# A fused attention and recurrence block: other banks for the sums of scores with x, an earlier split of x's second slab, and values copied ahead of a table load

**Trace summary.** How to read it: one execution, slowest core, us unless ns; L and a number is a source line. 1 busy time by engine, 2 the same in 40 slices (tenths; PEclk the granted TensorE clock), 3 DMA queues, 4 the chain that set the end, 5 groups by cost and what they waited for, 6 DMA issues and landing times.

```text
span 202.2 us, 3120 instructions; the slowest of 8 cores (198.8 to 202.2 us)
## 1 busy us (share of the span) xinstructions
PE 190.4 (94%) x1270; PEld 128.0 (63%) x1270; DVE 94.7 (47%) x181; ACT 70.3 (35%) x117; POOL 45.6 (23%) x72
## 2 busy tenths in 40 slices
PE   6899999989999999999949999999999999999990
PEld 6688886358736888858839998663333333566650
DVE  3665901698979999999954012060101100100015
ACT  2227453665377651245294234041111110140000
POOL 7400599404304999200000000013000000000000
PEclk9999999999999999999996999999999999999999
DMA  6999999999999999999999999999999999999201
GB/s 141 259 319 312 344 332 367 269 355 344 342 345 340 345 337 356 313 299 328 332 316 326 331 340 329 339 342 342 344 352 347 358 339 345 321 301 355 102 0 52
DMA packets 9454, 61.98 MB, mean 306 GB/s; under 512 B 1184, under 2 KB 1440, under 8 KB 2272
## 3 DMA queue, kind: packets, MB, share of 16 engines
q1 hardware_dynamic: 9296, 61.66, 91.6%
q10 hardware_dynamic: 144, 0.13, 0.2%
HBM read 61.52 MB, written 0.26 MB: 305 GB/s over the span
## 4 chain that ended last, share of the span: by engine, by line
PE 66%; DVE 22%; ACT 4%; issue 3%; DMA 3%; DVEq 0%; ACTq 0%
PE ps L550 19%; PE ps L702 13%; PE ps L453 5%; DVE score L1165 5%; PE ps L454 5%; PE ps L455 5%; DVE top L1163 5%; DVE ring_lo L1033 4%; PE ps L530 4%; PE ps L531 4%; PE ps L524 3%; DMA first_raw<-in_first 3%; ACT w_hi L806 2%; PE ps L639 2%; DVE acc L1118 1%
## 5 line engine op out<-in xcount | busy, mean ns | idle before, releaser
L550 PE MATMUL ps<-ring,x1T 128*64 128x512 f32 (+1 forms) x120 | 23.8, 538 | 0.1
L1252 DVE TENSOR_TENSOR h_n<-ps,silu_n 64x512 f32<-64x512 f32 (+1 forms) x6 | 3.9, 650 | 37.2 <-ACT silu_n L1000 37.2
L550 PE MATMUL ps<-more,x1T 128*64 128x512 f32 x72 | 16.6, 596 | 0.0
L550 PEld LDWEIGHTS ps<-ring,x1T 128*64 128x64 f32 x120 | 8.3, 137 | 13.0 <-issue 11.4
L1033 DVE TENSOR_TENSOR ring_lo<-ring,w_hi 128x2048 fp32r<-128x2048 f32 x6 | 13.7, 2286 | 4.8 <-ACT w_hi L806 4.7
L1000 ACT ACTIVATE silu_n<-ps 64x512 f32<-64x512 f32 (+1 forms) x6 | 3.3, 553 | 34.8 <-PE ps L550 34.8
L550 PE MATMUL ps<-ring,xo 128*64 128x512 f32 x64 | 14.2, 595 | 0.0
L1222 DVE BATCH_NORM_STATS2 stats<-ps 128x6 f32<-128x256 f32 x4 | 1.7, 432 | 25.8 <-PE ps L702 25.8
L453 PE MATMUL ps<-xT_hi,w_hi 128*128 128x512 f32 x32 | 12.9, 402 | 0.9 <-DVE ring_lo L1033 0.9
L1355 POOL TENSOR_TENSOR x<-x1n,norms 128x512 f32<-128x512 f32 x1 | 1.3, 1273 | 53.9 <-DVE x1n L1237 53.9
L453 PE MATMUL ps<-w_hi,xT_hi 128*128 128x512 f32 x32 | 12.7, 396 | 0.0
(11 more groups left out here) (189 smaller groups left out, 372.5 us busy)
## 6 DMA issues: line engine op xcount, KB each, us to landing
ring<-in_w_in SPq DMA_DIRECT2D x14, 1024.0 KB, 29.4
ring<-in_w_ffn SPq DMA_DIRECT2D x13, 1024.0 KB, 18.8
more<-in_w_ffn SPq DMA_DIRECT2D x9, 1024.0 KB, 14.8
more<-in_w_down SPq DMA_DIRECT2D x6, 1024.0 KB, 29.6
ring<-in_w_down SPq DMA_DIRECT2D x5, 1024.0 KB, 23.1
ring<-in_w_out SPq DMA_DIRECT2D x4, 1024.0 KB, 23.9
first_raw<-in_first SPq DMA_DIRECT2D x4, 512.0 KB, 7.6
first_raw<-in_first SPq DMA_DIRECT2D x2, 1024.0 KB, 13.8
```

What stands on the lines that cost most here:

```text
L550: last = mm(ps[OWN * half:OWN * (half + 1), o_bank, 0:cols], stationary, raw(n)[:, (2 * kk + half) * cols:(2 * kk + half + 1) * cols], sta ...
```

**Starting point.**

- time, median of 3 runs: 203.52 us (203.35 to 204.09)
- span of the profiled execution, slowest of 8 cores: 202.2 us (the cores: 198.8 to 202.2)
- TensorE busy: 190.4 us, 94% of the span
- VectorE busy: 94.7 us, 47%
- ScalarE busy: 70.3 us, 35%
- TensorE on the chain of work that ended last: 66% of the span
- read from HBM: 61.52 MB, 305 GB/s over the span

**Computes.**

```python
proj = x @ w_in[l]
dq, dk, dv, iq, ik, iw, hq, hf, hi, hg = jnp.split(proj, pts, axis=-1)
a = _dsa_attention(...)     # logits = q k - slopes * dist, masked to the top keys
                            # p = softmax(logits);  a = p @ v
o = _hgrn2(...)             # o = sum over earlier tokens of score * i,  i = x @ w_in[:, hi columns]
r = rms_norm(o) * hg_norm_g[l] * silu(hg)
x = _layer_norm(ALPHA * x + concat(a, r) @ w_out[l])
x = _layer_norm(ALPHA * x + (silu(x @ w_gate[l]) * (x @ w_up[l])) @ w_down[l])
```

**Patch.** The `y` units move from banks 1, 0, 1, 0 to banks 4, 5, 4, 0, and their waits follow: the first two wait for VectorE to have read the logits of banks 4 and 5, the third for the first `y` unit to be copied out, the fourth for the last values. On ScalarE `split_hi(6)` goes from among the copies of the values to right behind `split_hi(5)`, and the four copies of the values go ahead of the table load. On VectorE `split_lo(6)` goes from behind the normalizations to ahead of them.

```diff
+Y_BANK = (4, 5, 4, 0)
...
             kind = UNITS[j][2]
-            return IK_BANK if kind == "ik" else DV_BANK[OF_KIND[kind].index(j)] if kind == "dv" else j % 2
+            at = OF_KIND[kind].index(j)
+            return IK_BANK if kind == "ik" else DV_BANK[at] if kind == "dv" else Y_BANK[at] if kind == "y" else j % 2
...
-                if kind == "y":
-                    pe.wait_ge(unit_out, (OF_KIND["dv"][0], OF_KIND["dv"][3], j - 2, j - 2)[OF_KIND["y"].index(j)] + 1)
+                if kind == "y" and OF_KIND["y"].index(j) < 2:
+
+                    pe.wait_ge(masked, OF_KIND["y"].index(j) + 1)
+                elif kind == "y":
+
+                    pe.wait_ge(unit_out, (OF_KIND["y"][0], OF_KIND["dv"][3])[u] + 1)
                 elif j >= 2:
...
-                            last = three(ps[:, j % 2, 256 * part:256 * part + 256], hi[:, c], lo[:, c],
+                            last = three(ps[:, unit_bank(j), 256 * part:256 * part + 256], hi[:, c], lo[:, c],
                                          AT_hi[:, i, :], AT_lo[:, i, :], i == 0, i == TILES - 1)
...
             split_hi(5)
+            split_hi(6)
             act.wait_ge(mask_ready, 2)
             cp(gone[OWN:P, :], gone[0:OWN, :]).then_inc(mask_spread, 1)
             exps(0)
             exps(1)
             exps(2)
             exps(3)
+            for i in range(4):
+                out_of(dv[i])
             load_table(ACT.Sqrt)
-            for i in range(3):
-                out_of(dv[i])
-            split_hi(6)
-            out_of(dv[3])
             for i in range(4):
                 out_of(y[i])
...
+            split_lo(6)
             for g in range(PAIRS):
                 dve.wait_ge(exp_done, g + 1)
                 V.reciprocal(rinv[:, g:g + 1], rsum[:, g:g + 1]).then_inc(rinv_done, 1)
                 dve.wait_ge(rinv_done, g + 1)
                 V.tensor_scalar(probs[:, g, :], probs[:, g, :], rinv[:, g:g + 1], None, ALU.mult).then_inc(normed, 1)
-            split_lo(6)
```

**After the run.** Slower: a run takes 2.2% more time than it did.

The changed kernel takes 208.23 us (median of 4 runs, 207.95 to 209.17) against 203.44 us for the kernel before on the same chip (203.20 to 204.09): 1.022 times as long, 95% interval 1.0186 to 1.0255. So it is slower beyond the noise; whether by more than 2% the interval leaves open.

A forecast was written before the change was run, and what follows sets the result against it. TensorE was taken as the limit up to 101.66 us and as full from 150 to 190 us. 203.5 + 3.6 (later first sum) + 0.6 (lower clock) = 207.7 us, between 206.3 and 209.3 in 8 of 10 cases; slower 0.93.

The forecast's parts named there:

- The split cannot begin before the value products end, and holds the mask: Early split of x's second slab on ScalarE: waits for the last value products, about 102.05 us, with the mask copy behind.
- The chain from there: split, mask copy, four biases, first maximum, hand-overs; the first sum 3.6 us later: From 102.1 us: 1.93, 0.63, 2.73, 0.69 and about 0.2 us; first sum at 108.3 instead of 104.69.
- About 0.6 us more of low clock, an estimate: After TensorE's longer idle before the first sum, over 6 us: the clock costs an estimated 0.6 us more than before.
- The later ScalarE steps do not delay the third sum: Exponentials, values, table load under the first two sums: about 7 us from first maximum to emptied bank, just not delaying it.
- A delay or a gain should reach the end nearly whole, as TensorE is busy 40 of 40 us later on: TensorE from 150 to 190 us: busy 40.00 of 40 us, so a shift at the first sums reaches the end nearly whole.
- the time forecast for a mask that is not held up, 199.2 us: Rival: half of w_hi is free long before the value products end; whole gain arrives, 203.5 - 4.35 us; faster had chance 0.04.
- The bank change alone is worth 2.65 us of idle and 1.7 us of clock, 4.35 us: First sums need only the logits' maxima: removes 2.65 us of TensorE idle and 1.7 us of low clock after it.

**Why the prediction was right, and where it was not.**

The main cause of the slower kernel is the wait of one ScalarE instruction. The early split of the second slab of x writes the half of `w_hi`, the buffer of high parts, that the last value products still read, so it sat in front of the mask copy for 10.36 us; the mask came at 103.66 instead of 94.07 us, and TensorE idled 6.27 us instead of 2.65 before the first sum of scores with x. When that split alone was given a buffer of its own, in the same order of work, the idle went to nothing and the kernel took 202.23 us against 203.86 for the kernel before; with the split alone put back to its old place it took 200.96. The steps of the prediction, one by one:

- *The split cannot begin before the value products end, and holds the mask.* Shown, with its times: the split was forecast for about 102.1 and started at 101.73, the mask copy 1.93 us later.
- *The chain from there: split, mask copy, four biases, first maximum, hand-overs; the first sum 3.6 us later.* The idle grew by 6.27 - 2.65 = 3.62 us. The first sum started at 107.90 and not at the forecast 108.3, as the value products of this execution ended some 0.4 us earlier than before.
- *About 0.6 us more of low clock, an estimate.* From the first sum to the turning of the probabilities the eight cores took 0.80 us longer in the mean. On the slowest core, whose granted clock was 0.50 from 108 to 112 us, it was 0.53 (13.60 against 13.07).
- *The later ScalarE steps do not delay the third sum.* They did not, by about a microsecond: the first sum's bank was empty at 114.13 + 0.58 = 114.71 us, and the second sum ended near 115.9.
- *A delay or a gain should reach the end nearly whole, as TensorE is busy 40 of 40 us later on.* The delay did: 3.62 + 0.80 = 4.42 us by the rows, and the spans grew by 4.4. With the split put back the gain did too: 2.8 us by the rows, 2.9 measured. With the split in a buffer of its own it did not: the front gained 3.63 us, but all eight cores waited 1.2 to 2.7 us for the down weights, and 1.5 us arrived. That buffer also made a place for loaded slabs free later, and the cores had moved about 1.0 MB less by 108 us; so how much a faster front alone would meet of this wait is not shown, and the time forecast for a mask that is not held up, 199.2 us, was reached by no run. A full TensorE says that it waits for nothing now, not how far the transfers are ahead of it.
- *The bank change alone is worth 2.65 us of idle and 1.7 us of clock, 4.35 us.* The idle was right, the clock's share too large, as it was taken from the slowest core. In the kernel before, four cores took 11.97 to 11.98 us for the sums and four 12.92 to 13.07; with no idle at all (the split in a buffer of its own) they took 11.51. That is 0.99 us in the mean and not 1.7. With the split put back the measured gain is 2.9 us, with 0.6 us of new wait before the third sum. This term is not in the sum for the slower kernel.

The time itself, 207.7 forecast and 208.23 measured, holds, and it does so by the mechanism and not by luck: both terms of the sum, 3.6 and 0.6, were measured near their size. That an engine runs its queue strictly in order is also what the Trainium skill says of ScalarE ("TensorE: Matmul & The Clock Gate", the table at its head, row "Engine queue depth"): this trace agrees, with a mask that VectorE had ready near 93.6 us and that was copied at 103.66.

**What to carry to other kernels.**

Before work is moved earlier on an engine that runs in order, look up the last reader of what it writes: if that reader ends later than the new place, the move does not make the work earlier, it makes everything behind it later. Then list what stands behind it and who waits for that. And before a gain is priced at the removed idle, look how far ahead the transfers are at the end, and whether a borrowed buffer sets them back.

**What was unexpected of the hardware.**

With the split in a buffer of its own, a wait of 2.24 us for data, up to 189.82 us, was followed on the slowest core by 0.54 of full clock from 191 to 193 us, which is mostly the lower level of 1.2 GHz; another core of the same execution waited 2.2 us for the same data and stayed at 1.00. With the split put back, 0.6 us of idle left the clock at 1.00 (105 to 110 us). In the kernel before, 2.6 us of idle lowered the clock within the sums on some cores and not on others (0.66 and 1.00 from 105 to 110 us on two cores of one execution).

A switch of ScalarE's table cost its load and little else: after the change the value copies end at 110.67 + 2.03 = 112.70, the load takes 1.28 us from 112.72, and the next activation starts at 114.02. The Trainium skill ("ScalarE: Activation LUTs", What ACT_TABLE_LOAD costs) gives about 1283 ns for the load, which agrees, and about 1380 ns more for a drain, which does not show here: from copy to activation 1.32 us passed, and the measurement decides.
